# The value product of paired attention heads with tokens on partitions, divided by the softmax sums after it, and placed behind the next pair's first scores

### What is the reference?

```python
# window heads of mix: the sink is one more term of the sum
m = jnp.maximum(jnp.max(s, axis=-1, keepdims=True), sink)
p = jnp.exp(s - m)
denom = jnp.sum(p, axis=-1, keepdims=True) + jnp.exp(sink - m)
o = jnp.einsum('bnkgqs,bnskd->bnqkgd', (p / denom).astype(v.dtype), vb)
...
# top-k heads of mix
_, idx = lax.top_k(score, n_keep)
s = jnp.einsum('bqhd,bqkd->bhqk', qc, k_sel).astype(jnp.float32) * scale + bias
p = jax.nn.softmax(s, axis=-1).astype(v.dtype)
return jnp.einsum('bhqk,bqkd->bqhd', p, v_sel)
...
# fox
decay = c[:, :, q0:k_end, None] - c[:, :, None, :k_end]
logits = jnp.einsum('bqhd,bkhd->bhqk', q[:, q0:k_end], k[:, :k_end]) + decay
logits = jnp.where(dist >= 0, logits, NEG_INF)
p = jax.nn.softmax(logits, axis=-1)
outs.append(jnp.einsum('bhqk,bkhd->bqhd', p, v[:, :k_end]))
```

### What does the change do?

The turned probabilities become the stationary operand of the value product (a 128 x 128 block at a time) and the values the moving one (64 columns), so that the result has tokens on partitions. The division by the sums is taken off the probabilities and done once on the result, in one pass over 128 x 512: ScalarE copies it from PSUM to `ssq`, GpSimd multiplies it by the reciprocals (for the last pair VectorE does both from PSUM). TensorE then turns it with four transposes into the bank `STATB`, from which ScalarE and VectorE make the high and low parts. The value product of pair p now stands in the next slot, behind the first scores of pair p + 2, and the turn of its result at the end of the second part of that slot. The probabilities are turned in another order of key blocks (2 and 3 first), each group as soon as its exponentials are made; the last slots' filling is shared out anew. In diff, the turns take the new order too and the first group waits for the upper tiles alone. The diff, without bookkeeping of counts:

```diff
--- before.py
+++ after.py
@@ -54,12 +54,12 @@
 WIDE = dict(phases=[[(3, 0)], [(2, 0), (0, 3 * P)], [(1, 0)]], tiles=[slice(3, 4), slice(0, 3, 2), slice(1, 2)],
-            groups=[(0,), (1, 3), (2,)], turn_at={0: 0, 1: 0, 3: T - P, 2: 0},
-            slot_at={0: 0, 1: T, 3: 2 * T - P, 2: 2 * T}, spans=[(0, T), (T, T), (2 * T, 2 * P)],
+            groups=[(2, 3), (1,), (0,)], needs=[2, 3, 3], order=[2, 3, 1, 0], turn_at={2: 0, 3: 2 * P, 1: 0, 0: 0},
+            slot_at={2: 0, 3: 2 * P, 1: 3 * P, 0: 6 * P}, spans=[(0, 3 * P), (3 * P, 3 * P), (6 * P, T)],
             parts=[[0, 1], [2, 3], [4, 5]])
 NARROW = dict(phases=[[(3, 0), (2, NEAR)], [(1, 0), (0, NEAR)], []], tiles=[slice(2, 4), slice(0, 2), None],
-              groups=[(0, 2), (1, 3)], turn_at={0: 0, 2: NEAR, 1: 0, 3: NEAR},
-              slot_at={0: 0, 2: NEAR, 1: 2 * NEAR, 3: 3 * NEAR}, spans=[(0, 2 * NEAR), (2 * NEAR, 2 * NEAR - P)],
+              groups=[(2, 3), (0, 1)], needs=[1, 2], order=[2, 3, 0, 1], turn_at={2: 0, 3: NEAR, 0: 0, 1: NEAR},
+              slot_at={2: 0, 3: NEAR, 0: 3 * P, 1: 3 * P + NEAR}, spans=[(0, 3 * P), (3 * P, 2 * NEAR)],
               parts=[[0, 1], [2, 3], []])
 NP = KT
 T_ORDER = [3, 2, 1]
@@ -73,7 +73,7 @@
     early = stage.startswith("mix") and p < (HA + HB) // 2
     plan = dict(NARROW if narrow else WIDE, narrow=narrow, sparse=stage.startswith("mix") and not early)
     plan["act_groups"] = range(len(plan["groups"])) if early or stage == "diff" else (0, 2)
-    plan["pool_tiles"] = range(NT) if early else (0, 1)
+
     pieces = [[(x, i, at) for x in range(2) for i, at in part] for part in plan["phases"]]
     plan["pieces"] = pieces
     plan["before"] = [sum(len(q) for q in pieces[:ph]) for ph in range(len(pieces) + 1)]
@@ -81,9 +81,6 @@
     if stage == "diff":
         plan["parts"] = [[0], [1], [2]]
     plan["used"] = [ph for ph, part in enumerate(plan["phases"]) if part]
-    for key, pool in (("pool", True), ("dve", False)):
-        plan[key] = [ph for ph in plan["used"]
-                     if any((i in plan["pool_tiles"]) == pool for i, _ in plan["phases"][ph])]
     return plan
...
@@ -442,10 +440,19 @@
             return PROBS[kind(stage)]
-        def pair_rows(stage, p):
-
-            r = (JOB[stage] + 2 * p) % 4
+        def pair_rows(stage, p, ring=4):
+
+            r = (JOB[stage] + 2 * p) % ring
             return slice(r, r + 2)
+
+        def o_tokens(src):
+
+            return src[:, :].rearrange("p (i x d) -> p i x d", i=NT, x=2)
+
+        def o_factor(stage, p):
+
+            both = recip[:, pair_rows(stage, p, 8), :].rearrange("p x i -> p i x")
+            return both.unsqueeze(3).broadcast_to([P, NT, 2, HD])
         gain_at, at = {}, 0
         for g in GAINS:
@@ -660,21 +667,11 @@
                                         sub_var[:, u, :].unsqueeze(2).broadcast_to([P, NT, P]),
                                         ALU.mult).then_inc(sub_diag, 1)
-            def pair_scale(stage, p):
-
-                plan = PLAN[stage, p]
-                for u, ph in enumerate(plan["used"]):
-                    if ph not in plan["pool"]:
-                        continue
-                    pool.wait_ge(recip_ready, INVERTED[stage, p] + u + 1)
-                    for x in range(2):
-                        n = 2 * p + x
-                        g, job = JOB[stage] + n, softmax_job(stage, n)
-                        for i, _ in plan["phases"][ph]:
-                            if i in plan["pool_tiles"]:
-                                tile = ring_of(stage)[n % 4][:, off(i):off(i) + keys(job, i)[1]]
-                                ins = nc.gpsimd.tensor_scalar(tile, tile, recip[:, g % 4, i:i + 1], None, ALU.mult)
-                        ins.then_inc(pn_ready, 1)
+            def pair_norm(stage, p):
+
+                pool.wait_ge(recip_ready, NORMED[stage, p] + 1)
+                pool.wait_ge(o_copied, COPIED[stage, p] + 1)
+                nc.gpsimd.tensor_tensor(o_tokens(ssq), o_tokens(ssq), o_factor(stage, p), ALU.mult).then_inc(o_normed, 1)
             def low(c):
...
@@ -740,8 +738,8 @@
                             to, r = (decay_q, row + n) if n < 2 else (decay_k, row + n)
                             pool.dma_start(to[r:r + 1, col, :],
                                            part[FG_ROW + h:FG_ROW + h + 1, :]).then_inc(decay_in, 16)
-                    for p in range(NP):
-                        pair_scale(name, p)
+                    for p in range(NP - 1):
+                        pair_norm(name, p)
                 if name in CHAINED:
                     if name == "diff":
                         pool.wait_ge(x_done, X_FIRST["final"] + KT)
...
@@ -996,7 +996,12 @@
             def pair_out(stage, p):
                 act.wait_ge(pv_done, HEAD[stage] + 2 * p + 2)
-                nc.scalar.activation(O_HI[kind(stage)][p], OUT[:, :], ACT.Copy).then_inc(ohi_ready, 1)
+                nc.scalar.activation(ssq[:, :], OUT[:, :], ACT.Copy).then_inc(o_copied, 1)
+
+            def pair_high(stage, p):
+
+                act.wait_ge(o_turned, NORMED[stage, p] + 1)
+                nc.scalar.activation(O_HI[kind(stage)][p], STATB[:, :], ACT.Copy).then_inc(ohi_ready, 1)
             def pair_slots(stage, q0):
@@ -1011,7 +1016,9 @@
                             pair_exps(stage, p + 1, part)
                         if part == 0 and p + 1 + lead(stage) <= NP + 1:
                             hi(q0 + p + 1 + lead(stage))
-                pair_out(stage, NP - 1)
+                    if p >= 1:
+                        pair_high(stage, p - 1)
+                pair_high(stage, NP - 1)
             def head_out(v):
@@ -1482,8 +1489,8 @@
                 for i in tiles:
                     ins = nc.vector.scalar_tensor_tensor(a[:, off(i):off(i + 1)], b[:, off(i):off(i + 1)],
                                                          recip[:, m + 1, i:i + 1], a[:, off(i):off(i + 1)], ALU.mult, ALU.add)
+                ins.then_inc(pl_ready, 1)
                 if not upper:
-                    ins.then_inc(pl_ready, 1)
                     chain(nc.vector.scalar_tensor_tensor(sub_eps2[:, v, :], psum_r[:, m, :], SUBLN_EPS, psum_r[:, m, :],
                                                          ALU.mult, ALU.mult))
@@ -1506,36 +1513,36 @@
                                                    job["bias"](i), -SCALE, floor, ALU.add, ALU.min,
                                                    nmax[:, g % 4, i:i + 1]).then_inc(s_biased, 1)
-            def pair_sinks(stage, p, ph):
+            def pair_sinks(stage, p):
                 plan = PLAN[stage, p]
-                if plan["narrow"] and ph in plan["used"]:
-                    both = (slice(0, P), pair_rows(stage, p), plan["tiles"][ph])
-                    dve.wait_ge(s_biased, NT * (JOB[stage] + 2 * p) + plan["before"][ph + 1])
-                    nc.vector.tensor_tensor(sink_e[both], nmax[both], sinks2[:, MIX[stage], 2 * p:2 * p + 2, :],
-                                            ALU.add).then_inc(sinkin_ready, 1)
-
-            def pair_sums(stage, p, ph):
+                if plan["narrow"]:
+                    both = (slice(0, P), pair_rows(stage, p), slice(0, NT))
+                    dve.wait_ge(s_biased, NT * (JOB[stage] + 2 * p) + 2 * NT)
+                    for x in range(2):
+                        row = (JOB[stage] + 2 * p) % 4 + x
+                        ins = nc.vector.tensor_scalar(sink_e[:, row, :], nmax[:, row, :],
+                                                      sinks[:, MIX[stage], 2 * p + x:2 * p + x + 1], None, ALU.add)
+                    ins.then_inc(sinkin_ready, 1)
+
+            def pair_sums(stage, p):
                 plan = PLAN[stage, p]
-                if ph not in plan["used"]:
-                    return
-                both = (slice(0, P), pair_rows(stage, p), plan["tiles"][ph])
-                dve.wait_ge(p_ready, NT * (JOB[stage] + 2 * p) + plan["before"][ph + 1])
+                both = (slice(0, P), pair_rows(stage, p), slice(0, NT))
+                dve.wait_ge(p_ready, NT * (JOB[stage] + 2 * p) + 2 * NT)
                 if plan["narrow"]:
-                    dve.wait_ge(sink_ready, HA * MIX[stage] + 2 * p + ph + 1)
+                    dve.wait_ge(sink_ready, HA // 2 * MIX[stage] + p + 1)
                     chain(nc.vector.tensor_tensor(psum_r[both], psum_r[both], sink_e[both], ALU.add))
-                nc.vector.reciprocal(recip[both], psum_r[both]).then_inc(recip_ready, 1)
-                if ph in plan["dve"]:
-                    dve.wait_ge(recip_ready, INVERTED[stage, p] + plan["used"].index(ph) + 1)
-                    for x in range(2):
-                        n = 2 * p + x
-                        g = JOB[stage] + n
-                        for i, _ in plan["phases"][ph]:
-                            if i not in plan["pool_tiles"]:
-                                tile = ring_of(stage)[n % 4][:, off(i):off(i) + keys(softmax_job(stage, n), i)[1]]
```

(132 more changed lines are left out.)

1 line of the change is left out of this document (added).

### What did one profiled run look like?

The page is one execution under the profiler, slowest core; times in us unless marked ns, Lnnn a source line. Parts: engine busy times, 40 slices in busy tenths (PEclk is TensorE's granted clock), DMA queues, the critical chain, the costliest instruction groups (busy, mean ns, idle before and its releaser), DMA issues.

```text
span 3301.0 us, 42533 instructions
## 1 busy us (share of the span) xinstructions
PE 3190.7 (97%) x14834; PEld 2560.7 (78%) x14834; DVE 1780.7 (54%) x2737; ACT 1160.3 (35%) x1894; POOL 548.0 (17%) x506
## 2 busy tenths in 40 slices
PE   8999998999999999988999999989999999999998
PEld 7788765788888888765888877667888886688887
DVE  4434487543445344585543454557656555576474
ACT  4323235322223222344322232534324335344242
POOL 0000335300020000254100030231000432310003
PEclk9999999999999999999999999999999999999998
DMA  4355321233333333211333323112333231123332
GB/s 123 97 141 145 105 83 33 77 98 93 96 101 96 102 89 106 76 52 39 91 108 87 105 73 115 39 58 70 105 92 99 73 91 39 52 70 101 95 97 76
DMA packets 541547, 287.99 MB, mean 87 GB/s; under 512 B 14532, under 2 KB 537511, under 8 KB 541441
## 3 DMA queue, kind: packets, MB, share of 16 engines
q1 hardware_dynamic: 535936, 273.32, 28.7%
q0 software_dynamic: 5504, 13.31, 1.4%
HBM read 284.30 MB, written 10.02 MB: 89 GB/s over the span
## 4 chain that ended last, share of the span: by engine, by line
PE 83%; DVE 8%; POOL 4%; issue 2%; ACT 2%; DMA 0%; DVEq 0%; ACTq 0%; POOLq 0%
PE bank L1818 69%; PE bank L1832 4%; PE bank L2056 2%; PE bank L1849 2%; PE bank L1912 1%; PE bank L2097 1%; PE bank L2120 1%; POOL probs L676 1%; DVE w_lo L1223 1%; DVE norm_t L1308 1%; ACT w_hi L772 1%; POOL probs_mix L676 1%; PE bank L1890 1%; DVE score L1467 0%; POOL decay_q L741 0%
## 5 line engine op out<-in xcount | busy, mean ns | idle before, releaser
L772 ACT ACTIVATE w_hi<-w_raw 128x1024 fp32r<-128x1024 f32 (+2 forms) x477 | 533.2, 1119 | 1425.0 <-PE bank L1818 786.7
L1818 PE MATMUL bank<-h_hi,w_hi 128*128 128x512 f32 x2548 | 1000.8, 393 | 6.9 <-DVE h_lo L1248 3.8
L1818 PE MATMUL bank<-h_hi,w_lo 128*128 128x512 f32 x2548 | 992.4, 389 | 0.0
L1818 PE MATMUL bank<-h_lo,w_hi 128*128 128x512 f32 x2536 | 987.5, 389 | 0.0
L1223 DVE TENSOR_TENSOR w_lo<-w_raw,w_hi 128x1024 fp32r<-128x1024 f32 (+1 forms) x445 | 618.9, 1392 | 462.0 <-ACT w_hi L772 461.9
L1818 PEld LDWEIGHTS bank<-h_hi,w_hi 128*128 128x128 f32 x2548 | 477.8, 188 | 119.0 <-issue 14.5
L1818 PEld LDWEIGHTS bank<-h_hi,w_lo 128*128 128x128 f32 x2548 | 477.7, 187 | 101.0
L1818 PEld LDWEIGHTS bank<-h_lo,w_hi 128*128 128x128 f32 x2536 | 475.8, 188 | 100.1 <-issue 1.9
L1818 PE MATMUL bank<-act_hi,w_hi 128*128 128x512 f32 x924 | 360.6, 390 | 0.0
L1818 PE MATMUL bank<-act_lo,w_hi 128*128 128x512 f32 x924 | 360.4, 390 | 0.0
L1818 PE MATMUL bank<-act_hi,w_lo 128*128 128x512 f32 x924 | 360.3, 390 | 0.0
(11 more groups left out here) (321 smaller groups left out, 3973.9 us busy)
## 6 DMA issues: line engine op xcount, KB each, us to landing
w_raw<-in_ffn_w_gate_dram SPq DMA_DIRECT2D x88, 512.0 KB, 3.8
w_raw<-in_ffn_w_up_dram SPq DMA_DIRECT2D x88, 512.0 KB, 3.8
w_raw<-in_ffn_w_down_dram SPq DMA_DIRECT2D x64, 704.0 KB, 4.5
w_raw<-in_ffn_w_in_dram SPq DMA_DIRECT2D x88, 512.0 KB, 3.8
w_raw<-in_ffn_w_out_dram SPq DMA_DIRECT2D x32, 704.0 KB, 4.5
w_raw<-in_w_in_dram SPq DMA_DIRECT2D x34, 512.0 KB, 3.8
w_raw<-in_a_w_qkv_dram SPq DMA_DIRECT2D x24, 512.0 KB, 3.8
w_raw<-in_w_out_dram SPq DMA_DIRECT2D x16, 512.0 KB, 3.5
```

What stands on the lines that cost most here:

```text
L772: nc.scalar.activation(w_hi[c % 2][:, 0:nk, 0:cols], raw[c % 2][:, 0:nk, 0:cols], ACT.Copy).then_inc(hi_ready, 1)
L1818: mm = nc.tensor.matmul(result(c)[0:cols, :], w[b][:, k, 0:cols], x[k], start=(k == 0 and n == 0), stop=(k == nk - 1 and n == 2))
```

### How fast was the old version?

| | |
|---|---|
| Time, median of 3 runs | 3302.65 us (3301.19 to 3303.02) |
| The profiled execution's own time | 3302.81 us |
| Its span | 3301.0 us |
| TensorE matmul (PE) busy | 3190.7 us, 97% |
| TensorE weight load (PEld) busy | 2560.7 us, 78% |
| VectorE (DVE) busy | 1780.7 us, 54% |
| ScalarE (ACT) busy | 1160.3 us, 35% |
| GpSimd (POOL) busy | 548.0 us, 17% |
| Mean granted TensorE clock | 0.986 of full speed |

### What did the forecast say?

It took TensorE, busy for 97% of the span, to bound the kernel: 64 us more work + 3 us at stage ends - 30 us of waits = +37 us, put at +29 us for other short waits; 3332 us, between 3308 and 3352 us.

### Did it help?

The edit cost 1.7% of the run time.

| | before | after |
|---|---|---|
| Time, median | 3302.72 us | 3360.03 us (3356.46 to 3363.51, 4 runs) |
| Ratio to before | | 1.0174, 95% interval 1.0157 to 1.0192 |
| Span of the profiled execution | 3301.0 us | 3358.1 us |
| PE busy | 3190.7 us | 3261.2 us |
| DVE busy | 1780.7 us | 1751.7 us |

A forecast was written before the change was run, and what follows sets the result against it.

The forecast's parts named there:

- The price of the new product: Value products of 24 head pairs: 0.12 us a pass, wide pairs +2.4 us each (38 us), narrow pairs +1.8 us (14 us).
- The turns of the result: TensorE's four turns of the result for each pair: 96 at 0.12 us add 12 us.
- The waits that go: TensorE's waits for GpSimd's scaling, copies of turned probabilities and the mix stages' penalty: 30 of 33.3 us go.
- the ends of the stages: Last pair of each of three stages passes more engines before the last output blocks: about 1 us each, 3 us.
- "Other short waits behind VectorE may shrink too": Other short waits behind VectorE may shrink in longer slots; the sum of +37 us became a likeliest +29 us.
- Full clock taken for granted: Prices of TensorE's added work, such as 0.12 us a load, came with no term for a fall of its clock.
- The mix stages: Sixteen wide pairs, eight in each mix stage: value product +2.4 us each, 38 us; the penalty's 9.7 us wait shrinks.

### Why was the prediction wrong?

The forecast was 3332 us, within 3308 to 3352 us, slower; the time is 3360.03 us. The direction was right, the size was not: +57 us against +29 us. The kernel lost it in one stage. Fox, whose eight pairs were priced at some 20 us more, took 53.5 us more; the two mix stages took 5.2 us more.

**The main cause of the measured outcome** is the new work on TensorE, made dearer in fox by a new stall together with a fall of the clock: of fox's +53.5 us, 15.4 us are the dearer value product and 30.7 us the stall, 22.6 of them only because the clock falls where the two meet. With the stall and the new product TensorE spent 54.7 us of fox at half speed (1.2 GHz) against 3.4 us in the kernel before. Four versions of the changed kernel separate the terms. They differ in two things: whether VectorE frees the bank of the next scores before or after it makes the low part of the previous result, and the form of fox's value product. With the old form fox's result is laid out wrongly, and only the time is read.

| Fox stage, us (at half speed) | stall of 2.1 us before a slot | that stall cut to 0.8 us |
|---|---|---|
| new value product | 222.8 (54.7) | 192.1 (3.4) |
| old value product | 184.8 (10.2) | 176.7 (6.8) |

The kernel before took 169.3 us. So of +53.5 us, 7.4 us are there with neither of the two (the turns of the result, the end of the stage and changed short waits, not separated further), 15.4 us are the new product at full clock, 8.1 us the stall alone, and 22.6 us appear only where both meet (222.8 - 192.1 - 184.8 + 176.7). That is about half of the extra time at half speed, (54.7 - 3.4 - 10.2 + 6.8) / 2 = 24 us. The Trainium skill gives the same account in "TensorE: Matmul & The Clock Gate", section Terms: the penalty is about the throttled time times the part of the clock that is missing; in fox the trace agrees, 22.6 us beside 24. In fox's slots alone, without the start of the stage and the output product behind the slots, half speed was 51.2 us with stall and new product, 3.4 us with the stall and the old product, and none without the stall. The stage figures come from one execution each. The whole kernels say the same by their medians: with the stall cut the time was 3332.5 us, with the old product in fox 3323.5 us, with both 3316.2 us, so 20.2 us appear only where stall and new product meet (3360.0 - 3332.5 - 3323.5 + 3316.2).

**The price of the new product: right.** It was put at 0.12 us a pass, 4.8 us for a wide pair and 3.4 us for a narrow one, from weight loads that stood 0.13 us apart with one column behind each. It came to 4.8 us for a wide pair of mix, (14.2 + 13.8) / 8 = 3.5 us for a narrow one, and 37.3 / 8 = 4.7 us in fox once the clock held; before, a wide pair took 19.0 / 8 = 2.4 us. At full clock and at half clock the 40 loads of a pair take nearly all of the product's time, 4.54 of 4.68 us and 8.61 of 8.80 us, which fits loads that set the pace:

```profile
2758.79 4.54 PEld L2118 LDWEIGHTS bank<-v_all,probs_t 128*128 128x128 f32 x40 [0.24 <-issue]
...
2779.41 8.61 PEld L2118 LDWEIGHTS bank<-v_all,probs_t 128*128 128x128 f32 x40 [0.44 <-issue]
```

The Trainium skill has a formula in "TensorE: Matmul & The Clock Gate", section LDWEIGHTS (loading the stationary operand), by which a load's time goes by the number of its columns; for 128 columns it comes to an estimate of 107 ns. The trace agrees at full clock, 0.113 us each, and not at half clock, 0.215 us each. In "TensorEngine Tiling (Array Packing)", section When to Use Tiling, the Trainium skill advises the opposite of this change for a moving operand of 64 or fewer columns: swap the operands and let two matmuls run side by side on halves of the columns. That is the form before, and here it is twice as fast.

**The turns of the result: nearly right.** They were priced at 12 us for 96; their group is busy for 14.4 us.

**The waits that go: nearly right.** It said that 30 of 33.3 us would go. The waits for GpSimd's scaling went from 19.7 us to none, the one for the copies from 3.9 us to none, and the one for the penalty from 9.7 to 5.7 us: 27.6 us. It overlooked a second wait for copies of turned probabilities, 3.7 us in the mix stages, which went too, while 1.5 us of waits for ScalarE's copies came: 29.8 us in all. The 3 us for the ends of the stages came to 4.2 us, three waits of 1.4 us.

**"Other short waits behind VectorE may shrink too": wrong, and the first step that failed.** It took 8 us off the sum. Instead the scores' wait for the projection taken out by VectorE doubled, 9.3 to 18.5 us, of which 11.2 us lie in fox, one wait of 0.8 us and five of 2.1 us (0.9 us before). The reason was legible in the code: the low part of the previous result had been moved to the end of VectorE's slot, just ahead of the copy that frees the bank for the next scores, while the high part that it needs had moved to the end of ScalarE's slot, behind the last exponentials. With these two orders on VectorE exchanged, and nothing else, the wait in fox fell to 4.7 us and the kernel to 3332.5 us.

**Full clock taken for granted: wrong, and the larger miss.** Every price was taken at full clock, at which fox's slots had run in the kernel before, and the sum has no term for a fall of it. In the changed kernel four of the five stalls of 2.1 us brought the clock down, and the product of 64-column matmuls that came next ran at half speed for nearly its whole length, 8.7 to 8.8 us against 4.7 us, although TensorE was never idle in it; the clock returned only with the wide matmuls behind it. With the old product after the same stalls, one of the five was followed by half speed, for 3.4 us. With nine wide matmuls put between the stall and the new product, the clock fell after all four stalls but was back before the product or at most 1 us into it, and the product took 4.6 to 5.0 us. So the stall starts the loss and what follows it decides how long it lasts. Why one stall in five left the clock alone stays open.

**The mix stages: priced too dear by about 12 us, in part by the clock with the sign reversed.** By the prices above they should have got 41 us more work and 2 us at their ends, and lost some 26 us of waits, so +17 us; they took +5.2 us. Half speed there fell from 37.4 to 17.0 us; that the waits for GpSimd of up to 2.5 us had caused it is likely, but not shown. Runs of one and the same mix code show what that is worth: the stage of layer 0 took 137.6 us with 6.8 us at half speed and 139.9 us with 13.6 us, so 2.3 us for 6.8 us; that of layer 1 took 185.0 us with 10.2 us and 186.1 us with 13.6 us. By that rate, lower than the half found in fox, the 20.4 us are worth about 7 us. This term was read from the traces, and no run isolates it; the other 5 us stay open.

### What carries over to other kernels?

When work is moved behind another engine's order, write out for each engine what now stands ahead of the instruction that TensorE waits for next; here one exchange of two VectorE lines was worth 27.5 us. Price a stall of TensorE by what comes after it as well: behind 2 us of standing still, four of five products of narrow matmuls stayed at half speed nearly throughout, and wide matmuls got full speed back in 3 to 5 us. And a product with a 64-column moving operand and a fresh 128 x 128 load for each block costs what the loads cost, twice the price of the values held stationary for both heads side by side.

### What was not expected of the hardware?

- A stall of 2.1 us brought the granted clock to 0.50 in four of five slots with the 64-column product, and left it at 1.00 in the fifth (2828.88 us), whose product took 4.68 us. With the old product and five stalls of that length it fell in one slot, for 3.4 us. Waits of 0.8 us in the same place left it at 1.00 in every slot, with either product.
- An engine that is busy throughout can stay at half speed: the 64-column product's records cover 8.80 us without a gap, PE was busy for all of the 2 us stretches read in it, and the granted clock stayed 0.50.
- The pace of loads follows TensorE's clock: 40 loads of 128 x 128 took 8.61 us at half speed and 4.54 us at full speed, 0.215 and 0.113 us each.
- The interaction is larger than either half: in fox the stall was worth 8.1 us with the old product and 30.7 us with the new one.
